# Modulation matmuls regrouped over four column groups, and the row gathers of the experts issued together, in a two-layer hybrid trunk

### What does this kernel compute?

```python
def modulation(cond, w_ada, b_ada):
    m = jax.nn.silu(cond) @ w_ada + b_ada          # w_ada: 1024 x 6144 for each layer
    return [t[:, None, :] for t in jnp.split(m, 6, axis=-1)]

sh1, sc1, gt1, sh2, sc2, gt2 = modulation(cond, w_ada, b_ada)
h = rms_norm(x, norm1_g) * (1 + sc1) + sh1
# h @ w_in feeds three token mixers (convolution, gated linear attention, windowed attention)
z = sigmoid(m_a) * (y_a @ w_branch[0]) + sigmoid(m_b) * (y_b @ w_branch[1]) + sigmoid(m_c) * (y_c @ w_branch[2])
x = x + gt1 * (z @ w_out)
h2 = rms_norm(x, norm2_g) * (1 + sc2) + sh2
x = x + gt2 * hier_moe(h2, ...)                    # top-2 of 16 experts
```

### Which lines change?

The six blocks become three pairs. A pair's step (`ada_quad`) takes two loads and runs four matmuls whose outputs lie at partitions 0, 32, 64 and 96 of one PSUM bank. One pair of layer 1 is done in layer 0: half of it behind the output projection, half behind the router's logits. Pairs 1 and 2 of each layer stand around the first norm: in layer 0 pair 1 is spread between the tiles (`B_BEFORE`), in layer 1 it comes ahead of them; pair 2 follows the tiles. Bias and gain rows go through the `raw` ring. One list (`ITEMS`) now gives the order of SP's loads. The small constants move from ACT's queue, behind the tiles, to SP's, behind the first six loads (11 of the 15). `condT` comes with 2 DMAs and not 16; layer 0 no longer saves `x` and reloads the input. The first norm takes its root tile by tile; layer 1 loads `modB` and `modA` ahead of it. The merge uses three pairs of banks in turn (the fourth is free for the modulation) and drops `zt`, whose place `mrow` takes; ACT's sigmoid now also waits for the z of the column block before. `yg` holds five tiles, and the ten gathers have no wait between them. POOL's splits of layer 1 wait for PE's last use of the ring and not for `s_done`.

```diff
+B_BEFORE = ((3, 4, 5, 6, 7), (KC,) * TILES)
+    items = ada_items(0, 0, range(KC)) + [("rows", 0, 0)] if l == 0 else []
+    for p in (1, 2):
+        items += ada_items(l, p, range(KC)) + [("rows", l, p)]
+    for u, (what, n) in enumerate(ORDER):
+        items.append(("unit", l, u))
+    if l + 1 < DEPTH:
+        items += ada_items(l + 1, 0, range(KC)) + [("rows", l + 1, 0)]
...
+        mrow = at("mrow", [P, 512], F32, o_m + 3 * ROW)
-        yg = at("yg", [P, 2, 2, D], F32, o_ht + 16384)
+        yg = at("yg", [P, TILES, 2, D], F32, o_ht)
...
+        def merge_pair(n, i):
+            return (4 * n + i) % 3
...
+                for i, item in enumerate(ITEMS[l]):
+                    if i >= RAW:
+                        wait_free(ITEMS[l][i - RAW])
+                    elif l:
+                        sp.wait_ge(r_lo, SET + done * ROUND_UNITS + i + 1)
...
+                    if i == RAW - 1:
+                        load_small(l)
...
                     for t in range(TILES):
-                        if t >= 2:
-                            pool.wait_ge(r_added, SET + g * TILES + t - 1)
                         for k in range(2):
                             hold(pool)
                             nc.gpsimd.indirect_dma_start(
...
+            def load_mod(dst, b, loaded):
+                for g in range(2):
+                    act.dma_start(dst[:, g, :], mod_d[g:g + 1, b, :].broadcast_to([P, D])).then_inc(loaded, 16)
...
+                else:
+                    before = rounds_before(act, l)
+                    act.wait_ge(r_lo, SET + EXU + before * ROUND_UNITS)
+                    load_mod(modB, 0, s_modl)
+                    load_mod(modA, 1, s_modl)
+                    for t in range(TILES):
+                        first_root(l, t, before)
+                    act.dma_start(x_d.rearrange("(t p) d -> p t d", p=P), x[:, :, :]).then_inc(s_xsav, 16)
...
+                        if n:
+                            act.wait_ge(s_z, SET + l * KC + n)
+                        A(in_two(sg[:, i, :]), two(merge_pair(n, 2 * i)), ACT.Sigmoid).then_inc(s_sig, 1)
...
+                if l == 0:
+                    add_rows(0, 0)
+                first_norm(0)
+                first_norm(1)
+                for t in range(TILES):
+                    hT_low(t)
+                    if t + 2 < TILES:
+                        first_norm(t + 2)
+                add_rows(l, 1)
+                add_rows(l, 2)
...
                 V.tensor_tensor(Em[:, :, :], E1[:, :, :], E2[:, :, :], ALU.add).then_inc(s_rM, 1)
+                if l + 1 < DEPTH:
+                    add_rows(l + 1, 0)
...
+            def ada_quad(l, p, k):
+                for i in range(2):
+                    item = ("ada", l, 2 * p + i, k)
+                    pe.wait_ge(s_raw[SLOT[item]], SET + LANDED[item])
+                for c in range(4):
+                    rows_ = raw[:, SLOT["ada", l, 2 * p + c // 2, k], 512 * (c % 2):512 * (c % 2) + 512]
+                    ins = mm(ps[32 * c:32 * c + 2, ada_bank(l, p), :], condT[:, k, :], rows_, start=(k == 0), stop=(k == KC - 1))
+                ins.then_inc(s_ada, 1)
...
+                for t in range(TILES):
+                    while quads < B_BEFORE[l][t]:
+                        ada_quad(l, 1, quads)
+                        quads += 1
+                    pe.wait_ge(s_h, SET + l * 2 * TILES + t + 1)
...
+                for k in range(KC):
+                    ada_quad(l, 2, k)
                 pe.wait_ge(s_hT, SET + (l + 1) * TILES)
...
-                    feature(l, "mB", n, 0, hT)
+                    feature(l, "mB", n, merge_pair(n, 0), hT)
...
+                    pe.wait_ge(s_sig, SET + g + 1)
+                    feature(l, "yC", n, merge_pair(n, 3), yT, nk=4, chunk0=8)
...
+                if l + 1 < DEPTH:
+                    pe.wait_ge(s_x1, SET + l * 2 * TILES + TILES)
+                    for k in range(KC // 2):
+                        ada_quad(l + 1, 0, k)
...
+                if l + 1 < DEPTH:
+                    for k in range(KC // 2, KC):
+                        ada_quad(l + 1, 0, k)
                 pe.wait_ge(s_rM, SET + l + 1)
```

More of the change, by code:

```diff
@@ L395, in build @@
         r_ys = [sem(f"expert_rows_stored{i}") for i in range(2)]
-        s_yg = [gather_sem(f"token_rows_loaded{i}") for i in range(2)]
-        r_first, r_added, s_done = sem("first_row_weighed"), sem("round_added"), sem("layer_done")
+        s_yg = [gather_sem(f"token_rows_loaded{i}") for i in range(TILES)]
+        r_first, s_done = sem("first_row_weighed"), sem("layer_done")
+        r_added = [sem(f"round_added{i}") for i in range(TILES)]
         s_fsd, s_fy = sem("final_root"), sem("final_ready")
@@ L533, in _ @@
                     done = rounds_before(sp, l)
[L535 to L538, removed]
+                for i, item in enumerate(ITEMS[l]):
+                    if i >= RAW:
+                        wait_free(ITEMS[l][i - RAW])
                     elif l:
[L540 to L553, removed]
+                        sp.wait_ge(r_lo, SET + done * ROUND_UNITS + i + 1)
+                    if item[0] == "ada":
+                        load_ada(item)
+                    elif item[0] == "rows":
+                        load_rows(item)
+                    else:
+                        load_unit(l, item[2])
+                    if i == RAW - 1:
+                        load_small(l)
                 sp.wait_ge(s_info, SET + l + 1)
@@ L639, in _ @@
                 if l:
-                    pool.wait_ge(s_done, SET + l)
+                    before = rounds_before(pool, l)
+                    pool.wait_ge(r_used, SET + SPL + before * ROUND_UNITS)
+                    hold(pool)
                 for u in range(UNITS):
@@ L698, in roots, with first_root, store_mod @@
                 A(sd, ss, ACT.Sqrt, bias=eps, scale=1.0 / D).then_inc(s_sd, 1)
+            def first_root(l, t, added=None):
+                if added is not None:
+                    act.wait_ge(r_added[t], SET + added)
+                    hold(act)
+                act.drain()
+                A(junk[:, :], x[:, t, :], ACT.Square, accum_out=ss[:, t:t + 1])
+                act.drain()
+                A(sd[:, t:t + 1], ss[:, t:t + 1], ACT.Sqrt, bias=eps, scale=1.0 / D).then_inc(s_sd, 1)
+            def store_mod(l, p):
+                act.wait_ge(s_mrow, SET + l * ADA_PAIRS + p + 1)
+                rows_ = mod_d.rearrange("g b (c n) -> g (b c) n", c=2)
+                for g in range(2):
+                    act.dma_start(rows_[g, 4 * p:4 * p + 4, :], mrow[g:P:32, :]).then_inc(s_mst, 16)
+            def load_mod(dst, b, loaded):
+                for g in range(2):
+                    act.dma_start(dst[:, g, :], mod_d[g:g + 1, b, :].broadcast_to([P, D])).then_inc(loaded, 16)
             act.wait_ge(s_x0, SET + 32)
```

293 lines of the change are left out of this document (155 added, 138 removed).

### Where does the old version spend its time?

One profiled execution on the slowest core, in us unless ns is written; L12 is line 12 of the kernel. 1 busy time (PEld: TensorE's weight loads), 2 busy tenths in 40 slices (PEclk: granted clock), 3 DMA queues, 4 the chain that ended last, 5 costly groups with the idle time before them and its releaser, 6 DMA issues.

```text
span 2283.8 us, 31254 instructions
## 1 busy us (share of the span) xinstructions
PE 2002.1 (88%) x11778; PEld 1686.3 (74%) x11778; DVE 1108.6 (49%) x1514; ACT 671.0 (29%) x954; POOL 621.9 (27%) x421
## 2 busy tenths in 40 slices
PE   6989999999999985699858999999999998738980
PEld 1279999888899874577314999998889997736760
DVE  0423676544233325688433276655542322458874
ACT  1022222233200001577311333313340000217762
POOL 0043333322355530100102433332224554000001
PEclk9999999999999995799979999999999999759995
DMA  8842222211233413899868222221112333159974
GB/s 270 303 142 62 61 61 58 54 45 49 65 92 89 151 42 112 287 378 375 310 252 250 66 55 57 65 51 49 44 49 84 96 100 139 65 175 348 377 272 153
DMA packets 304903, 328.52 MB, mean 144 GB/s; under 512 B 48548, under 2 KB 246308, under 8 KB 304772
## 3 DMA queue, kind: packets, MB, share of 16 engines
q1 hardware_dynamic: 259992, 237.17, 33.2%
q10 hardware_dynamic: 37296, 62.33, 7.8%
q0 software_dynamic: 7488, 27.27, 3.3%
HBM read 290.17 MB, written 36.54 MB: 143 GB/s over the span
## 4 chain that ended last, share of the span: by engine, by line
PE 75%; DVE 8%; ACT 5%; DMA 4%; issue 4%; ACTq 3%; DVEq 1%; POOL 0%; POOLq 0%; SPq 0%; PEldq 0%
PE ps L1605 41%; PE ps L1619 7%; PE ps L1644 5%; PE ps L2002 5%; PE ps L1850 2%; DVE w_lo L1519 2%; ACT w_hi L998 2%; PE ps L1697 2%; DMA yg<-expert_scratch,pos 2%; PE ps L1960 1%; PE ps L1993 1%; PE ps L1841 1%; DMA raw<-in_w_ada 1%; PE ps L1708 1%; PE ps L1718 1%
## 5 line engine op out<-in xcount | busy, mean ns | idle before, releaser
L632 POOL CAST w_hi<-raw 128x1024 fp32r<-128x1024 f32 (+2 forms) x182 | 171.1, 940 | 1029.4 <-PE ps L1605 776.0
L1605 PE MATMUL ps<-hT_hi,w_hi 128*128 128x320 f32 (+1 forms) x1760 | 411.8, 315 | 5.8 <-DVE hT_lo L1087 5.8
L634 POOL TENSOR_TENSOR w_lo<-raw,w_hi 128x1024 fp32r<-128x1024 f32 (+2 forms) x182 | 400.6, 2201 | 28.4 <-issue 2.5
L1605 PE MATMUL ps<-hT_lo,w_hi 128*128 128x320 f32 (+1 forms) x1760 | 404.7, 311 | 0.0
L1605 PE MATMUL ps<-hT_hi,w_lo 128*128 128x320 f32 (+1 forms) x1760 | 404.4, 311 | 0.0
L1605 PEld LDWEIGHTS ps<-hT_hi,w_hi 128*128 128x128 f32 (+1 forms) x1760 | 294.6, 189 | 17.7 <-issue 8.4
L1605 PEld LDWEIGHTS ps<-hT_hi,w_lo 128*128 128x128 f32 (+1 forms) x1760 | 296.0, 188 | 1.2
L1605 PEld LDWEIGHTS ps<-hT_lo,w_hi 128*128 128x128 f32 (+1 forms) x1760 | 296.0, 188 | 1.1
L1644 PE MATMUL ps<-raw,condT 128*2 128x512 f32 x384 | 170.3, 601 | 51.8 <-DMA raw<-in_w_ada 28.2
L1644 PEld LDWEIGHTS ps<-raw,condT 128*2 128x2 f32 x384 | 31.7, 85 | 186.0 <-issue 145.9
L660 POOL DMA_INDIRECT xg<-h_scratch,sidx x32 | 30.2, 943 | 445.2 <-PE ps L1993 266.2
(11 more groups left out here) (260 smaller groups left out, 3264.7 us busy)
## 6 DMA issues: line engine op xcount, KB each, us to landing
raw<-in_w_in SPq DMA_DIRECT2D x108, 512.0 KB, 4.0
raw<-in_w_ada SPq DMA_DIRECT2D x96, 512.0 KB, 5.6
raw_more<-in_w_exp_down SPq DMA_DIRECT2D x72, 256.0 KB, 6.9
raw<-in_w_exp_gate SPq DMA_DIRECT2D x68, 256.0 KB, 5.7
raw<-in_w_exp_up SPq DMA_DIRECT2D x68, 256.0 KB, 7.0
expert_scratch<-yo ACTq DMA_DIRECT2D x32, 512.0 KB, 6.1
raw_more<-in_w_exp_gate SPq DMA_DIRECT2D x60, 256.0 KB, 6.4
raw_more<-in_w_exp_up SPq DMA_DIRECT2D x60, 256.0 KB, 7.7
```

The source lines that it names most:

```text
L632: nc.gpsimd.tensor_copy(w_hi[:, ring, 0:n], raw[:, slot, 0:n])
L634: nc.gpsimd.tensor_tensor(w_lo[:, ring, 0:n], raw[:, slot, 0:n], w_hi[:, ring, 0:n].bitcast(F32), ALU.subtract).then_inc(s_split, 1)
L1605: ins = mm(ps[0:m, 2 * b + c, 0:HT], w[:, k * m:(k + 1) * m], act_pair[h][:, chunk0 + k, HT * c:HT * (c + 1)], start=(k == 0 and i == 0), ...
```

### How fast was the old version?

| what | value |
|---|---|
| median of 3 runs | 2279.37 us (2273.79 to 2283.01) |
| the profiled execution's own time | 2285.59 us |
| its span, first to last instruction | 2283.8 us |
| PE busy | 2002.1 us, 88% of the span |
| DVE, ACT, POOL busy | 1108.6, 671.0, 621.9 us |
| DMA over the span | 328.52 MB, mean 144 GB/s |
| chain that ended last, by engine | PE 75%, DVE 8%, ACT 5%, DMA 4%, issue 4%, ACTq 3% |

### Faster or slower?

The kernel now needs 1.6% less time.

The changed kernel takes 2240.2 us, the median of four runs (2235.9 to 2248.5), against 2279.2 for the kernel before, run beside it on the same chip: a ratio of 0.9835, with a 95% interval of 0.980 to 0.987. That is 39 us less; 62.5 were forecast, for a median of 2217, and the result lies inside the range of 2190 to 2250. The two profiled executions show the same more finely: spans of 2283.8 and 2238.4 us, 45.4 apart (the one before lay 6.2 above its median, the one after on its own, so some 6 of the 45 are the spread between runs).

A forecast was written before the change was run, and what follows sets the result against it. PE is dense in mixers and merge, so time comes only from both layers' heads and the end, with DMA limiting the heads: 19 + 34 + 10.5 - 1 = 62.5 us less, median 2217, range 2190 to 2250.

The forecast's parts named there:

- The quad: Modulation passes: four column groups stream at once, so two loads' matmuls take 0.87 us, under their 2.6 us of loading.
- the rival without overlap: Modulation passes: column groups do not overlap, 3.46 us a quad, only 25.5 us saved, 2254 us; chance 0.10.
- Layer 0's head: Start of layer 0 up to `gate_logits`: starts at 117 instead of 135.9, minus 19 us (8 to 28).
- Router of layer 0: Layer 0's router, where half of layer 1's first pair runs: plus 1 us, mostly DVE's two row operations.
- Gathers and layer 1's head: Layer 1 up to `gate_logits`: all ten gathers issued at once, start at 1217.5 instead of 1251.7, minus 34 us.
- The end and the merge: Last tile adds bound by DVE, 2255.5 against 2266.0, minus 10.5 us (8 to 12); the merge unchanged, 0.
- the rival of a serial merge: Merge: waits for z and the sigmoid close a loop, 6.0 us a column block, 96 in all, 2313 us; chance 0.05.
- The rival in which everything flows: Heads and router: no pause in the ring, clock stays high, 92 us saved, 2187 us; chance 0.08.

The follow-up runs named there:

- the run with the hold: Against the changed kernel, SP holds the last four quads' loads in layer 0's router until two normed tiles are stored; 2234.5 us, ratio 0.9775.
- five arrangements: Changed kernel with small loads moved and pair 2's quads between tiles or modulation partly or wholly in the merge; 2208.7 to 2212.5 us.

### Why was the prediction right or wrong?

**The quad, right.** Four column groups were put at 0.87 us from a row with two. A pass lasts 0.59 us at least, and eight of them ran in 0.97 us in a dense stretch and in 1.04, first start to last end, between tiles. They run in two waves of four, as PE's timeline of the changed kernel shows in two narrow windows, at 88.3 and 88.8 us; the rival without overlap (3.46 us) is dead.

```profile
88.15 0.61 PE L1728 MATMUL ps<-raw,condT 128*2 128x512 f32 x4
...
88.58 0.61 PE L1728 MATMUL ps<-raw,condT 128*2 128x512 f32 x4
```

The 2.38 times that the Trainium skill ("TensorE: Matmul & The Clock Gate", Part 3, Measured speedup) gives for three groups made an estimated 1.1 us. The trace does not decide between that and 0.87: the 1.04 includes a modelled end, and in the merge a quad costs 0.97 us, or 1.15 with what it adds beside it.

**Layer 0's head, wrong: 0.9 us of 19** (1 to 4.5 in the five traces of this head). `gate_logits` came 18 us behind the forecast 117, and three steps lost 6 to 7 us each. The first was "their issue on SP is hidden behind the six loads in flight, and without that cover would cost some 10 us": the cover is too short, since six loads last to about 24 us and the eleven issues to 28, and pair 0's sum came at 48.2 instead of 41. Its price of 10 was named and was about right (8 to 12 measured), and should have been the forecast; in the trace before, ACT had issued these very loads, with four others, from 114.4 to 133.6. The second was the way from that sum to the norm, where "I keep these distances, less some contention" left 18.5 us (41 to 59.5): it took 25.0 (48.21 to 73.16), and 16.7 in the kernel whose head has pair 0 alone (39.86 to 56.57). The third was the rate: 1.32 us a load, from the best stretch. Behind the last tile the stream ran at 318 GB/s instead of 398, and a head without holes at 346, so from the last turned tile to the last quad 25.3 us went by and not 19. Behind the last quad 3 us came back.

**Router of layer 0, undersized: 5.2 us for 1.** DVE's two row operations cost 0.6: from `Em` to the rank step 1.65 us instead of 1.04. Most of the other 4.6 are the loads of the early pair, as the run with the hold shows (3.5 to 4.4 back). They were counted as hidden because their PE passes were; but they share the DMA with the stores that the norm's two buffers wait for.

**Gathers and layer 1's head, right in sum, 30.2 for 34.** The pairs landed 5.1 us apart as forecast, and the norm ran at 1159.78, where 1160 stood. That the two agree so closely is luck: the gathers began at 1118.87 and not at 1115.83, so from the first gather the norm took 40.9 us and not 44. Pair 2's last quad ended 22.4 us behind the last turned tile instead of 15, for the rate again: 299 GB/s from 1182 to 1202. The forecast read the gain chiefly as a matter of the gathers; the runs show 7 us for these and 21 for the early pair, whose rows no longer have to be waited for.

**The end and the merge, right.** DVE adds five tiles without a gap, 10.1 us for 10.5; the merge is unchanged to 0.01 us, and the rival of a serial merge is dead. The rival in which everything flows fell with the 7 us in which the ring stood full and the DMA moved 1 GB/s.

**What came by itself.** 2.9 us behind each head and 4.5 in the second router are 10 us of clock that no step forecast. Without them the spans would lie 35 us apart, little more than half of the 62.5, and the median near 2250, the upper end of the range: that the result lies well inside it is luck in part.

### What carries over to other kernels?

Price a DMA twice: its bytes, and the time that its issue holds the engine that issues it, above all for small loads whose elements lie apart, behind a queue of large ones (here 10.76 us for two of 2 KB); put these where the issuing engine has nothing to do. For the length of a stage take a mean rate over a stage as mixed as the one to come, not the best stretch, and ask of every moved load whose stores and loads it now shares the engines with. When work leaves a bound of the stream for a stretch where PE is dense, compare both prices first: here they lay within 3 to 6 us of each other in the traces, and five arrangements met at times that cannot be told apart, some 1.3% below the changed kernel. And when a run with a part taken out is longer, look in which stretch: of the 17 us without the early pair, 7 stood where nothing had been changed.

### What was not expected?

- **The price of small loads by queue.** The same eleven loads held SP for 18.6 us behind six large loads and ACT for 24 beside the stream; POOL issued them in 8.1 at the start of the run. The Trainium skill ("DMA: Bandwidth & Descriptors", Issuing engine by pattern) names the path of SP and ACT as the generally faster one. For these loads in this place the trace says otherwise, though POOL's eleven ran ahead of the stream and not behind it, so the engine and the moment are not told apart.
- **The clock of the second router.** The same 40 turns of layer 1's second norm, with the 48 logit passes between them, took 19.4 us in the kernel before and 13.2 after (windows of the kernel before, then of the changed one):

```profile
1978.00:1998.00 20.00, 19.23 (x91) 18.87 (x92) 10.02 (x9) 4.30 (x5) 0.00 (x0) 0.50 0.34 136
```

```profile
1948.00:1962.00 14.00, 12.92 (x91) 12.55 (x92) 10.33 (x9) 4.24 (x5) 0.00 (x0) 0.74 0.49 196
```

  The granted clock was 0.50, the 1.2 GHz level throughout, against 0.74, a mixture of both levels, after the same work in both: 9 of the 20 us ahead busy, at 0.82 and 0.85. No edit touches this stretch. All runs whose layer 1 had pair 2 behind its tiles show the short form (one of them 16.3 us), the kernel before and the others the long one; why was not tried.
